# ScalarE scales the last activations, VectorE multiplies them in pairs, and the throwaway matmuls at the end get shorter

## The chip, the cores and the metric

The kernel runs on one core of one Trainium2 chip. The metric is the device time of one execution in microseconds (us), as a median over runs. Three runs of the kernel before took 3034.40, 3034.72 and 3034.74 us.

## The reference

The reference runs one transformer block on 512 tokens of 1024 features, and then two layers of a second block on 528 tokens (16 of them are meta tokens that the output leaves out). All of it is float32. The change touches only the last step, the norm at the very end:

```python
def rmsnorm(x, g):
    xf = x.astype(jnp.float32)
    y = xf * lax.rsqrt(jnp.mean(xf * xf, axis=-1, keepdims=True) + EPS)
    return (y * g.astype(jnp.float32)).astype(x.dtype)

# end of second_block, after the two layers (each ends in a swiglu added with factor 0.5)
    h = rmsnorm(h, final_norm)
    return h[:, N_META:]
```

So an output element is x times a number of its token (the inverse root of the token's mean square) times a weight of its feature.

## The kernel before, in words

Activations lie with the features on the 128 partitions: `xT` holds eight tiles of 128 features by 528 tokens, of which the last stage uses 512. Every matrix product is made of float32r halves: ScalarE copies a weight tile to `w_hi` (`split_hi`), VectorE takes the rest into `w_lo` (`split_lo`), TensorE multiplies high by high, high by low and low by high. `d_next(d)` is this step for unit d + 2 of the last product of a feed-forward stage; the stage has 28 units, 0 to 27, and each `d_next(d)` waits until TensorE has finished unit d.

The last stage, `ffn2(1, 1)`, works two output tiles at a time. Tiles 6 and 7 close in units 26 and 27. After each of them VectorE runs `d_final(s)`: it scales the product out of PSUM (L2221), adds it to `xT` (L2224), squares the new tile (L2226), and for tile 6 adds the square to `sumsq` (L2231). Then comes VectorE's `d_next(26 + s)`, a split (L1550) of a weight tile that nothing multiplies any more. ScalarE has its own `d_next(26)` and `d_next(27)` (L825), whose results are not used either; they wait for the end of units 26 and 27.

The norm then goes from engine to engine:

- TensorE, `sum_tokens`: multiplies `sumsq` by a column of ones (L2679) to sum over features, runs throwaway products (`keep_busy`, L2705), and sums the square of tile 7 (L2679) as soon as VectorE has it.
- ScalarE, `token_root` (L830): the root of the mean square, a 128x4 tile. It is the only work of ScalarE after `d_next(27)`. Its square root needs a table load, which ScalarE does ahead of the wait for the sums.
- VectorE, `token_inverse` (L1556): the reciprocal of that tile.
- TensorE, one more throwaway product (`keep_busy(1)`, L2705) and then `spread` (L2698): it turns the 128x4 tile into a 128x512 tile in PSUM bank 4, with the token's factor on every partition.
- VectorE (L2641): for each tile k, `h_spare = xT * weight * factor` in one instruction of 128x512, eight of them.
- SyncE (L732): waits for `y_out` to reach k + 1, and issues the store of tile k, 256 KB each, eight of them. Then it waits for all to land.

Each engine runs its own instructions in the order in which they are written; the engines meet only through semaphores. `y_weighted` is a semaphore that an earlier norm has brought to 8. `h_spare` shares its memory with `h_lo`, which nothing reads any more at the end.

Of the kernel before, what the change touches and what calls it, by code (L numbers as in the profile page):

```python
# [9 lines left out]
ACT = mybir.ActivationFunctionType  # L10
ALU = mybir.AluOpType
# [3 lines left out]
P = 128  # L15
DM = 1024
KT = DM // P
SEQ = 512
# [20 lines left out]
LAYERS = 2  # L39
# [48 lines left out]
N_GAINS = 4 + 3 * LAYERS + 1  # L88
# [28 lines left out]
def program(nc, x_d, meta_d, stream_d, params_d, const1_d, const2_d, bias_lhs_d, bias_rhs_d, scratch, out_d):  # L117
    ctx = ExitStack()
    with ctx:
        def alloc(stack, name, shape, dt=F32):  # L120
            return stack.enter_context(nc.sbuf_tensor(name, shape, dt))

        def sem(name):
            return ctx.enter_context(nc.semaphore(name))


        xT = alloc(ctx, "xT", [P, KT, T2])
# [7 lines left out]
        with ExitStack() as s:  # L135
            h_spare = alloc(s, "h_spare", [P, KT, T2])
# [12 lines left out]
        params = alloc(ctx, "params", [P, N_PARAMS])  # L149
# [8 lines left out]
        warm = alloc(ctx, "warm", [P, 2])  # L158
# [8 lines left out]
        def par(name):  # L167
            a, n = PARAMS[name]
            return params[:, a:a + n]

        gain = par("gain").rearrange("p (n k) -> p n k", k=KT)
# [3 lines left out]
        ident, ones, eps = par("ident"), par("ones"), par("eps")  # L175
# [99 lines left out]
        ps = ctx.enter_context(nc.psum_tensor("ps", [P, 8, 512], F32))  # L275
# [6 lines left out]
        slot_free = [sem("slot_free0"), sem("slot_free1")]  # L282
# [7 lines left out]
        sumsq_done, stat_ps, std_done = sem("sumsq_done"), sem("stat_ps"), sem("std_done")  # L290
        inverse_done, spread_done = sem("inverse_done"), sem("spread_done")
        x_new, h_hi_done, h_lo_done = sem("x_new"), sem("h_hi_done"), sem("h_lo_done")
        y_weighted = sem("y_weighted")
# [43 lines left out]
        y_out, y_sent = sem("y_out"), sem("y_sent")  # L337
# [15 lines left out]
        def halves(ap, n):  # L353

            return ap.rearrange("p (a n) -> p a n", a=1 if n == T1 else 2)
# [9 lines left out]
        def spreads(r):  # L365

            return {1: 1, 3: 2}.get(r, 3)
# [9 lines left out]
        def following(half, s):  # L377

            return half + 1, s
# [136 lines left out]
        def ffn2_base(which, L):  # L516

            return (U_B2 // 2 + RING_LAYER // 2 * L + which * (RING_FF2 + N_MIX + KT) // 2,
                    G_B2 // 2 + GROUPS_LAYER // 2 * L + which * (GROUPS_FF2 + KT) // 2,
                    FF1_TILES + FF2_TILES * (2 * L + which))  # L520
# [41 lines left out]
        def d_landed(which, L, p):  # L562

            return landed(which, L, N_WIN // 2 + p - 1, 1)
# [5 lines left out]
        def d_kind(d):  # L570

            return D_ORDER[d // 7][d % 7] if d >= 7 else "plain"
# [21 lines left out]
        def d_mixed(kind):  # L594

            return w_mix[:, D_MIXED[kind], :].rearrange("p a n -> p (a n)")
# [223 lines left out]
        def _(act):  # L820
            def split_hi(half, s, n=KT * P):

                act.wait_ge(w_arrived[s], 16 * half + 16)
                wait(act, unit_done, 2 * half + s - 1)
                nc.scalar.activation(w_hi[:, s, 0:n], w_raw[:, s, 0:n], ACT.Copy).then_inc(hi_done, 1)  # L825

            def token_root(r):

                act.wait_ge(stat_ps, r + 1)
                nc.scalar.activation(root, ps[:, 4, 0:NBLK], ACT.Sqrt, bias=eps, scale=1.0 / DM).then_inc(std_done, 1)  # L830

            def stat_root(r, n):

                nc.scalar.activation(warm[:, 1:2], eps, ACT.Sqrt)
                act.wait_ge(stat_ps, r + 1)
                nc.scalar.activation(halves(std[:, 0:n], n), bank(stat_bank(r), n), ACT.Sqrt, bias=eps,
                                     scale=1.0 / DM).then_inc(std_done, 1)
# [312 lines left out]
            def ffn2(which, L):  # L1150
# [133 lines left out]
                q = 3 + 3 * L + 2 * which  # L1284
# [63 lines left out]
                if which == 1 and L < LAYERS - 1:  # L1348
                    plain_h(0, L + 1, range(KH))
                    split_hi(*following(ffn2_base(0, L + 1)[0], 0))  # L1350
                if (which, L) == (1, LAYERS - 1):
                    token_root(q + 2)
                else:
                    stat_root(q + 2, n_tok)
# [189 lines left out]
        def _(dve):  # L1544
            V = nc.vector

            def split_lo(half, s, n=KT * P):

                dve.wait_ge(hi_done, 2 * half + s + 1)
                V.tensor_tensor(w_lo[:, s, 0:n], w_raw[:, s, 0:n], w_hi[:, s, 0:n].bitcast(F32), ALU.subtract  # L1550
                                ).then_inc(lo_done, 1)
# [450 lines left out]
            def ffn2(which, L):  # L2002
# [5 lines left out]
                r = halves(rstd[:, 0:n_tok], n_tok)  # L2008
# [148 lines left out]
                q = 3 + 3 * L + 2 * which  # L2157
# [23 lines left out]
                def d_next(d):  # L2181
                    kind = d_kind(d + 2) if d + 2 < N_DOWN else "plain"
                    if kind not in D_MIXED:
                        split_lo(*following(u0 + FF2_TILES + d // 2, d % 2), BLK if d in (3, 4) else KT * P)
                        return
                    dve.wait_ge(hi_done, down + d + 3)
                    V.tensor_tensor(w_lo[:, d % 2, :], d_mixed(kind), w_hi[:, d % 2, :].bitcast(F32), ALU.subtract
                                    ).then_inc(lo_done, 1)
                    if kind == "A":
                        dve.drain()  # L2190
                        dve.wait_ge(s1_in[1], d_landed(which, L, (d + 2) // 7))
                        V.tensor_tensor(w_mix[:, 1, :], w_mix[:, 0, :], w_mix[:, 1, :], ALU.add)
                        dve.drain()
                        V.tensor_tensor(w_mix[:, 2, :], w_mix[:, 1, :], w_mix[:, 2, :], ALU.add).then_inc(win_sum, 1)
# [10 lines left out]
                final = (which, L) == (1, LAYERS - 1)  # L2205
# [28 lines left out]
                def d_out(p, s, between=None, then=None):  # L2234
                    y = tmp[:, 2, 0:n_tok]
                    base = d_banks(which, L, p)[s]
                    step = V.tensor_tensor(y.rearrange("p (a n) -> p a n", a=2), ps[:, base:base + 2, 0:hn],
                                           cp[:, 2 * s:2 * s + 2, :], ALU.add)
                    if p < D_PAIRS:
                        step.then_inc(slot_free[s], 1)  # L2240
                    if between is not None:
                        between()
                    dve.drain()
                    V.tensor_tensor(y, y, rstd[:, 0:n_tok], ALU.mult)
                    dve.drain()
                    take(2 * p + s, y, inc=p == D_PAIRS, then=then)
# [41 lines left out]
                def ended(d):  # L2288
                    dve.drain()
                    dve.wait_ge(unit_done, down + d + 1)  # L2290
# [38 lines left out]
                for s in range(2):  # L2329
                    ended(26 + s)  # L2330
                    if final:
                        d_final(s)
                    else:
                        d_out(3, s)
                    d_next(26 + s)
                if which == 1 and L < LAYERS - 1:
                    t_early(0, L + 1)
                if (which, L) == (1, LAYERS - 1):
# [298 lines left out]
                ffn2(1, L)  # L2637

            dve.wait_ge(spread_done, spreads(4 + 3 * LAYERS))
            for k in range(KT):  # L2640
                V.scalar_tensor_tensor(h_spare[:, k, 0:SEQ], xT[:, k, 0:SEQ], gain[:, N_GAINS - 1, k:k + 1],  # L2641
                                       ps[:, 4, :], ALU.mult, ALU.mult).then_inc(y_out, 1)


        @block.tensor
        def _(pe):
            T = nc.tensor
# [27 lines left out]
            def sum_tokens(r):  # L2675

                def token_sums(src, first):
                    for c in range(NBLK):
                        last = T.matmul(ps[:, 4, c:c + 1], src[:, c * P:(c + 1) * P], ones[:, 0:1],  # L2679
                                        start=first and c == 0, stop=not first, skip_group_check=True)  # L2680
                    return last

                pe.wait_ge(sumsq_done, KT * (r + 1) - 1)
                token_sums(sumsq, True)
                keep_busy({1: 0, 3: 1}.get(r, 2))
                if r == 1:
                    pe.wait_ge(sq_tile, 2 * KT)
                else:
                    pe.wait_ge(sumsq_done, KT * (r + 1))
                token_sums(tmp[:, 3, :], False).then_inc(stat_ps, 1)  # L2690
                if r == 1:
                    pe.sem_inc(sumsq_done, 1)
# [6 lines left out]
                                    start=True, stop=True)  # L2699
                last.then_inc(spread_done, 1)  # L2700

            def keep_busy(count):

                for _ in range(count):
                    T.matmul(ps[:, 7, :], ones, params[:, 0:512], start=True, stop=True)  # L2705

            def carry():

# [62 lines left out]
            for u, k in [(u, k) for u in range(2) for k in range(KT)]:  # L2771
                pe.wait_ge(lo_done, u + 1)
                pe.wait_ge(h_lo_done, k + 1)
                for r, (w, x) in enumerate(((w_hi, h_hi), (w_hi, h_lo), (w_lo, h_hi))):
                    last = T.matmul(ps[:, 6 + u, :], w[:, u, k * P:(k + 1) * P], x[:, k, 0:SEQ],
                                    start=k == 0 and r == 0, stop=k == KT - 1 and r == 2)
# [4 lines left out]
            for p in range(2):  # L2781
                last = T.matmul(ps[0:N_BIAS, p, 0:N_DIST // 2], bias_lhs, bias_rhs[:, p * N_DIST // 2:(p + 1) * N_DIST // 2],
                                start=True, stop=True)
# [189 lines left out]
            for u, ks in ((0, range(0, 7)), (1, range(0, 3)), (0, range(7, 8)), (1, range(3, 8))):  # L2973
                pe.wait_ge(lo_done, U_OUT1 + u + 1)
                for k in ks:
                    merged(k)
                    for r, (w, x) in enumerate(((w_hi, m_hi), (w_hi, m_lo), (w_lo, m_hi))):
                        last = T.matmul(ps[:, 2 * u, :], w[:, u, k * P:(k + 1) * P], x[:, k, :],
                                        start=k == 0 and r == 0, stop=k == KT - 1 and r == 2)
# [488 lines left out]
                mixer(L)  # L3468
                ffn2(1, L)
            sum_tokens(4 + 3 * LAYERS)  # L3470
            keep_busy(1)
            spread(4 + 3 * LAYERS)


# [175 lines left out]
```

## Time and profile before

| | |
|---|---|
| median of three runs | 3034.72 us |
| the profiled execution, its own time | 3034.21 us |
| span of its trace | 3032.5 us |
| outside the span | 1.75 us |
| TensorE busy | 3017.9 us (100%) |
| VectorE busy | 2123.2 us (70%) |
| ScalarE busy | 1450.8 us (48%) |
| last product of the last stage ends | 3019.2 us |
| last product of the norm ends | 3024.5 us |
| last VectorE instruction ends | 3029.9 us |

TensorE is busy up to the last product, so nearly all of the span is TensorE's. The change lies in the last 13 us. There the engines take turns, and what counts is which wait ends last. The profiled execution took 0.51 us less than the median.

### The profile page before, as it was taken

What the parts mean: (1) busy time and instruction counts of PE and PEld (TensorE: products, weight loads), DVE (VectorE), ACT (ScalarE), POOL (GpSimd) and SP (SyncE); (2) the same over time, 40 slices, a digit from 0 to 9 for tenths busy, and PEclk for the clock granted to TensorE, in tenths of its full rate; (3) what the DMA queues carried; (4) which work ended last, traced back from release to release, by engine and by line L of the source; (5) the groups of instructions that cost most, each with busy time, mean ns of one, the idle gap of its engine ahead of it and who ended that gap; (6) DMA issues with size and microseconds to landing.
All of it is one profiled execution on the core that took longest, in us unless ns stands there. A gap on an engine that the chain in (4) does not pass through costs nothing.

```text
span 3032.5 us, 55694 instructions
## 1 busy us (share of the span) xinstructions
PE 3017.9 (100%) x20562; PEld 2759.3 (91%) x20562; DVE 2123.2 (70%) x3141; ACT 1450.8 (48%) x2555; POOL 190.2 (6%) x237
## 2 busy tenths in 40 slices
PE   9999999999999999999999999999999999999998
PEld 7778887888888899999999999999999999989998
DVE  5545645773576488877667788868887776778876
ACT  4454424442343365534752555535554465255542
POOL 1000000000000011100000011001110000001100
PEclk9999999999999999999999999999999999999999
DMA  4111322222222267533221477336753321257734
GB/s 162 63 63 63 105 95 101 97 90 97 97 90 97 83 175 177 145 118 102 67 64 58 140 179 183 105 112 170 176 156 112 105 70 64 71 145 189 176 105 125
DMA packets 131033, 347.94 MB, mean 115 GB/s; under 512 B 14798, under 2 KB 16334, under 8 KB 130752
## 3 DMA queue, kind: packets, MB, share of 16 engines
q1 hardware_dynamic: 103536, 292.34, 28.6%
q0 software_dynamic: 27056, 53.16, 10.4%
q8 instruction: 107, 1.75, 0.2%
q14 instruction: 46, 0.38, 0.0%
q10 hardware_dynamic: 288, 0.31, 0.0%
HBM read 343.58 MB, written 2.17 MB: 114 GB/s over the span
## 4 chain that ended last, share of the span: by engine, by line
PE 79%; issue 16%; DVE 3%; ACT 1%; POOL 1%; DVEq 1%; DMA 0%; POOLq 0%; SPq 0%; ACTq 0%
PE ps L2661 25%; PE ps L2797 10%; PE ps L3073 9%; PE ps L3070 9%; PE ps L3071 8%; PE ps L3139 6%; PE ps L3428 3%; PE ps L2814 1%; PE ps L3121 1%; PE ps L3122 1%; PE ps L3123 1%; PE ps L2882 1%; PE ps L3206 1%; DVE w_lo L1550 0%; PE ps L2870 0%
## 5 line engine op out<-in xcount | busy, mean ns | idle before, releaser
L825 ACT ACTIVATE w_hi<-w_raw 128x1024 fp32r<-128x1024 f32 (+1 forms) x325 | 340.5, 1048 | 577.3 <-PE ps L2661 262.8
L1550 DVE TENSOR_TENSOR w_lo<-w_raw,w_hi 128x1024 fp32r<-128x1024 f32 (+1 forms) x333 | 402.7, 1209 | 204.2 <-ACT w_hi L825 197.8
L2661 PE MATMUL ps<-h_hi,w_hi 128*128 128x512 f32 (+1 forms) x832 | 274.5, 358 | 0.8 <-DVE w_lo L1550 0.5
L2661 PE MATMUL ps<-h_lo,w_hi 128*128 128x512 f32 (+1 forms) x832 | 273.7, 357 | 0.0
L2661 PE MATMUL ps<-h_hi,w_lo 128*128 128x512 f32 (+1 forms) x832 | 272.6, 356 | 0.0
L3206 PE MATMUL ps<-h_hi,w_hi 128*128 128x264 f32 (+1 forms) x864 | 253.8, 294 | 0.4 <-DVE mix L2373 0.3
L3206 PE MATMUL ps<-h_hi,w_lo 128*128 128x264 f32 (+1 forms) x864 | 245.1, 284 | 0.0
L3206 PE MATMUL ps<-h_lo,w_hi 128*128 128x264 f32 (+1 forms) x864 | 244.6, 283 | 0.0
L1191 ACT ACTIVATE h_spare<-ps 128x264 f32<-128x264 f32 (+1 forms) x304 | 118.3, 389 | 134.3 <-PE ps L3073 134.0
L3073 PE MATMUL ps<-t_hi,w_lo 128*128 128x264 f32 (+1 forms) x608 | 173.2, 285 | 0.0
L3073 PE MATMUL ps<-h_hi,w_lo 128*128 128x264 f32 (+1 forms) x608 | 173.1, 285 | 0.0
L3071 PE MATMUL ps<-t_lo,w_hi 128*128 128x264 f32 (+1 forms) x608 | 172.6, 284 | 0.0
L3206 PEld LDWEIGHTS ps<-h_hi,w_hi 128*128 128x128 f32 x864 | 162.6, 188 | 10.9 <-issue 7.9
L3070 PE MATMUL ps<-t_hi,wx_hi 128*128 128x264 f32 (+1 forms) x608 | 171.9, 283 | 0.7 <-DVE wx_lo L2035 0.7
L3070 PE MATMUL ps<-h_hi,w_hi 128*128 128x264 f32 (+1 forms) x608 | 172.5, 284 | 0.0
L3070 PE MATMUL ps<-t_hi,w_hi 128*128 128x264 f32 (+1 forms) x608 | 172.4, 284 | 0.0
L2661 PEld LDWEIGHTS ps<-h_hi,w_hi 128*128 128x128 f32 x832 | 147.3, 188 | 27.5 <-DVE w_lo L1550 1.5
L3073 PE MATMUL ps<-t_hi,wx_lo 128*128 128x264 f32 (+1 forms) x608 | 172.1, 283 | 0.0
L3071 PE MATMUL ps<-h_lo,w_hi 128*128 128x264 f32 (+1 forms) x608 | 171.9, 283 | 0.0
L3071 PE MATMUL ps<-t_lo,wx_hi 128*128 128x264 f32 (+1 forms) x608 | 171.5, 282 | 0.0
L2661 PE MATMUL ps<-f_lo,w_hi 128*128 128x512 f32 (+1 forms) x564 | 171.5, 342 | 0.0
L2661 PE MATMUL ps<-f_hi,w_hi 128*128 128x512 f32 (+1 forms) x564 | 171.2, 341 | 0.0
(491 smaller groups left out, 8692.9 us busy)
## 6 DMA issues: line engine op xcount, KB each, us to landing
w_raw<-in_stream SPq DMA_DIRECT2D x384, 512.0 KB, 3.3
s_raw<-in_stream SPq DMA_DIRECT2D x152, 256.0 KB, 4.3
s_raw<-in_stream POOLq DMA_DIRECT2D x152, 256.0 KB, 4.1
tmp<-in_stream SPq DMA_DIRECT2D x76, 256.0 KB, 4.9
w_raw<-in_stream SPq DMA_DIRECT2D x32, 256.0 KB, 2.6
w_mix<-in_stream SPq DMA_DIRECT2D x24, 256.0 KB, 3.4
w_mix<-in_stream SPq DMA_DIRECT2D x12, 512.0 KB, 4.7
w_mix<-in_stream POOLq DMA_DIRECT2D x24, 256.0 KB, 4.7
```

The costliest lines, as they stand in the source:

```text
L825: nc.scalar.activation(w_hi[:, s, 0:n], w_raw[:, s, 0:n], ACT.Copy).then_inc(hi_done, 1)
L1191: nc.scalar.activation(copies[:, slot, :], ps[:, bank_no, 0:hn], ACT.Copy, scale=scale).then_inc(copied, 1)
L1550: V.tensor_tensor(w_lo[:, s, 0:n], w_raw[:, s, 0:n], w_hi[:, s, 0:n].bitcast(F32), ALU.subtract).then_inc(lo_done, 1)
L2661: last = T.matmul(out[:, p, :], w[:, s, j * P:(j + 1) * P], x[:, k, c0:c1], start=start and j == 0 and r == 0, stop=stop and j == len(ks) ...
L2797: last = T.matmul(out, w[:, s, k * P:(k + 1) * P], x[:, k, 0:SEQ], start=k == 0 and r == 0, stop=k == KT - 1 and r == 2)
L2814: last = T.matmul(ps[:, b0 + br, :], w[:, s, k * P:(k + 1) * P], x[:, k, :], start=k == group[0] and r == 0, stop=k == group[-1] and r == 2)
L3070: T.matmul(ps[:, out, 0:hn], w_up[:, c], x_up[:, k0 + j, cols], start=start and j == 0, stop=False, skip_group_check=shared)
L3071: T.matmul(ps[:, out, 0:hn], w_up[:, c], x_low[:, k0 + j, cols], start=False, stop=False, skip_group_check=shared)
L3073: last = T.matmul(ps[:, out, 0:hn], w_low[:, c], x_up[:, k0 + j, cols], start=False, stop=stop and j == KH - 1, skip_group_check=shared)
L3139: last = T.matmul(ps[:, number[name], 0:hn], w[:, d % 2, c], x[:, k, cols], start=name not in begun, stop=ends and r == 2 and D_CLOSE[p][n ...
L3206: last = T.matmul(out, w[:, s, k * P:(k + 1) * P], x[:, k, cols], start=k == 0 and r == 0, stop=k == KT - 1 and r == 2)
L3428: last = T.matmul(bank((6, 0)[s], n_out)[:, p, :], w[:, s, k * P:(k + 1) * P], x[:, k % 4, c0:c1], start=first and k == ks[0] and r == 0, ...
```

## The change

Four edits, all at the end of the kernel.

1. ScalarE, between its `d_next(27)` and `token_root`: a small square root (128x1), and then eight activations that write `h_spare[k] = xT[k] * weight[k]` as 128x512 tiles. Each has a wait ahead of it: tiles 0 to 6 for `sumsq_done`, tile 7 for `slot_free[1]`, which VectorE raises at L2224. Each raises `y_weighted`.
2. VectorE no longer runs `d_next(27)` in the last stage.
3. VectorE waits for `y_weighted` to reach 16, and multiplies `h_spare` in place by the factor, two tiles (128x1024) in one instruction; each raises `y_out` by 2. There are four of them.
4. TensorE: in the last `sum_tokens` the throwaway products between the two sums are one of 512 columns and one of 256 instead of two of 512; the one ahead of `spread` has 256 columns instead of 512.

```diff
                 if (which, L) == (1, LAYERS - 1):
+                    nc.scalar.activation(warm[:, 1:2], eps, ACT.Sqrt)
+                    for k in range(KT):
+                        if k < KT - 1:
+                            act.wait_ge(sumsq_done, KT * (q + 2) + k + 1)
+                        else:
+                            act.wait_ge(slot_free[1], ffn2_base(0, LAYERS)[1])
+                        nc.scalar.activation(h_spare[:, k, 0:SEQ], xT[:, k, 0:SEQ], ACT.Identity,
+                                             scale=gain[:, N_GAINS - 1, k:k + 1]).then_inc(y_weighted, 1)
                     token_root(q + 2)
...
-                    d_next(26 + s)
+                    if not (final and s):
+                        d_next(26 + s)
...
             dve.wait_ge(spread_done, spreads(4 + 3 * LAYERS))
-            for k in range(KT):
-                V.scalar_tensor_tensor(h_spare[:, k, 0:SEQ], xT[:, k, 0:SEQ], gain[:, N_GAINS - 1, k:k + 1],
-                                       ps[:, 4, :], ALU.mult, ALU.mult).then_inc(y_out, 1)
+            dve.wait_ge(y_weighted, 2 * KT)
+            for k in range(0, KT, 2):
+                y = h_spare[:, k:k + 2, 0:SEQ]
+                V.tensor_tensor(y, y, ps[:, 4:5, :].broadcast_to([P, 2, SEQ]), ALU.mult).then_inc(y_out, 2)
...
-                keep_busy({1: 0, 3: 1}.get(r, 2))
+                keep_busy({1: 0}.get(r, 1))
+                if r == 4 + 3 * LAYERS:
+                    keep_busy(1, 256)
...
-            def keep_busy(count):
+            def keep_busy(count, n=512):
 
                 for _ in range(count):
-                    T.matmul(ps[:, 7, :], ones, params[:, 0:512], start=True, stop=True)
+                    T.matmul(ps[:, 7, 0:n], ones, params[:, 0:n], start=True, stop=True)
...
             sum_tokens(4 + 3 * LAYERS)
-            keep_busy(1)
+            keep_busy(1, 256)
             spread(4 + 3 * LAYERS)
```

## Rows read from the trace of the kernel before

**Rows 1.** The chain that ended last, 3005 to 3033: start us, us, what.
```profile
3021.84 0.79 PE ps L2679 x8
...
3023.59 0.91 PE ps L2698 x8
...
3024.52 0.75 DVE h_spare L2641
```

**Rows 2.** Timeline of ScalarE, 3013 to 3033: start us, us, instruction [idle before <-releaser].
```profile
3019.32 1.06 ACT L825 ACTIVATE w_hi<-w_raw 128x1024 fp32r<-128x1024 f32 x1 [4.61 <-PE ps L3139]
3020.40 1.28 ACT L830 ACT_TABLE_LOAD   x1
3022.66 0.26 ACT L830 ACTIVATE norm_work<-ps,params 128x4 f32<-128x4 f32 x1 [0.98 <-PE ps L2679]
```

**Rows 3.** Timeline of VectorE, 2995 to 3034.
```profile
3020.82 0.69 DVE L2226 TENSOR_TENSOR tmp<-xT 128x512 f32<-128x512 f32 x1
3021.43 1.22 DVE L1550 TENSOR_TENSOR w_lo<-w_raw,w_hi 128x1024 fp32r<-128x1024 f32 x1
...
3024.52 5.36 DVE L2641 SCALAR_TENSOR_TENSOR h_spare<-xT,params,ps 128x512 f32<-128x512 f32 x8 [1.38 <-PE ps L2698]
```

**Rows 4.** Timelines of TensorE's products and weight loads (PEld), 3017 to 3034.
```profile
3021.68 0.95 PE L2679 MATMUL ps<-params,tmp 128*128 128x1 f32 x8
...
3023.43 1.05 PE L2698 MATMUL ps<-params,norm_work 128*128 128x128 f32 x8
...
3021.56 0.97 PEld L2679 LDWEIGHTS ps<-params,tmp 128*128 128x128 f32 x8 [0.55 <-DVE tmp L2226]
...
3023.19 1.10 PEld L2698 LDWEIGHTS ps<-params,norm_work 128*128 128x128 f32 x8 [0.43 <-DVE norm_work L1556]
```

**Rows 5.** Timeline of ScalarE, 2680 to 2700: table load and four scaled tiles.
```profile
2684.91 1.28 ACT L1260 ACT_TABLE_LOAD   x1
...
2686.31 2.55 ACT L1133 ACTIVATE f<-xT,params 128x512 f32<-128x512 f32 x4
2688.77 1.04 ACT L825 ACTIVATE w_hi<-w_raw 128x1024 fp32r<-128x1024 f32 x1
```

**Rows 6.** Timeline of ScalarE, 1375 to 1400: scaled tiles with waits between them.
```profile
1394.69 3.86 ACT L841 ACTIVATE h_hi<-xT,params 128x528 fp32r<-128x528 f32 x6
```

**Rows 7.** Timeline of ScalarE, 1028 to 1062: an earlier norm.
```profile
1040.78 0.20 ACT L1124 ACTIVATE warm<-params 128x1 f32<-128x1 f32 x1
1043.90 1.06 ACT L825 ACTIVATE w_hi<-w_raw 128x1024 fp32r<-128x1024 f32 x1 [2.92 <-PE ps L2661]
1045.34 0.72 ACT L1111 ACTIVATE y_ffn<-y_ffn,params 128x512 f32<-128x512 f32 x1 [0.39 <-DVE tmp L1948]
1046.45 0.26 ACT L830 ACTIVATE norm_work<-ps,params 128x4 f32<-128x4 f32 x1 [0.39 <-PE ps L2679]
```

**Rows 8.** Timeline of VectorE, 503 to 506: a product of two tiles with PSUM.
```profile
504.38 1.22 DVE L1619 TENSOR_TENSOR y_merge<-y_merge,ps 128x1024 f32<-128x1024 f32 x1 [0.45 <-PE ps L2698]
```

**Rows 9.** SyncE's timelines, 2995 to 3034, and the landing time of L732.
```profile
3025.36 4.87 SPq L732 DMA_DIRECT2D out<-h_spare  x8
...
3029.90 0.33 SPq L732 DMA_DIRECT2D out<-h_spare  x1
...
DMA to landing us min/median/max: 2.1/2.1/2.2
```

**Rows 10.** Stretches: engines' busy us, PEclk, share of the DMA engines, GB/s.
```profile
3024.50:3029.00 4.50, 0.00 (x0) 0.00 (x0) 4.48 (x7) 0.00 (x0) 0.00 (x0) 1.00 0.64 242
...
3029.20:3029.40 0.20, 0.00 (x0) 0.00 (x0) 0.20 (x2) 0.00 (x0) 0.00 (x0) 0.53 1.00 379
...
3026.20:3026.40 0.20, 0.00 (x0) 0.00 (x0) 0.20 (x1) 0.00 (x0) 0.00 (x0) 1.00 0.96 369
...
3031.60:3031.80 0.20, 0.00 (x0) 0.00 (x0) 0.00 (x0) 0.00 (x0) 0.00 (x0) 0.50 0.08 21
```

**Rows 11.** The throwaway products at the kernel's start: ns min/median/max of one.
```profile
L2770 PE MATMUL ps<-norm_work x12: 592/593/1220, 1.6 to 8.1; 128*128 128x512 f32 x12
```

## The prediction

> **What bounds the kernel now.** The page's first part has TensorE busy for 3017.9 of 3032.5 us, so up to the last product at 3019.2 nothing outside TensorE counts, and the change touches nothing before that point. I therefore read only the last 13 us: first the chain that ended last, then each engine's timeline there, then the stretches for the clock and the DMA engines.
>
> The chain shows a relay without a second runner. The sums of the last square take TensorE to 3022.63 (3021.84 + 0.79) [rows 1]. ScalarE takes the root at 3022.66 [rows 2], VectorE inverts it, TensorE spreads it by 3024.50 [rows 1, 4], and VectorE starts its eight products at 3024.52 [rows 3]. Call that last instant T. From the root's start to T there are 1.86 us; from T to the end of the span 7.94 us. In the last part the stores matter: SyncE issues the first at 3025.36, 0.84 after T, the last at 3029.90, and each lands 2.1 us after its issue [rows 9]. The DMA engines run at a share of about 1.0 from 3026.2 to 3031.6 [rows 10], 5.4 us for 2.1 MB. So the stores keep pace with VectorE (one tile each (5.36 - 0.75) / 7 = 0.66 us) but have nothing to spare.
>
> The reader should look most of all at ScalarE. It idles 4.61 us before 3019.32 and has 0.98 us of idleness before the root [rows 2]. The first gap is on the wrong side of `d_next(27)`, which waits for unit 27. An engine runs its instructions in order, so work that is written behind `d_next(27)` can't use that gap.
>
> **ScalarE, the step that decides.** Eight scaled tiles now stand between `d_next(27)` and the root. All their waits are for things done by 3020.72 (L2224 of tile 7 ends ahead of L2226's start at 3020.82 [rows 3]), so they hold nothing up. What the engine does: the copy ends at 3020.38, the table load starts at 3020.40 as before [rows 2]. In the same pattern of load, small activation and scaled 128x512 tiles earlier in the trace, the first tile starts 2686.31 - 2684.91 = 1.40 us after the load, and the instruction behind four tiles starts at 2688.77, so a tile takes (2688.77 - 2686.31) / 4 = 0.615 from start to start [rows 5]. Hence the first tile at 3021.80, and behind eight of them, 8 x 0.615 = 4.92 later, the root at 3026.72 instead of 3022.66, **+4.06 us**.
>
> Bounds: a wait between two tiles could spoil their overlap. The row with such waits, already met, has six tiles of 528 columns in 3.86 us; with 0.72 for one alone [rows 7] that is (3.86 - 0.72) / 5 = 0.63 from start to start [rows 6], so I allow 0.0 to +0.1 us for that. The other end, a tile at no overlap with 0.72 and a gap of 0.03, would give +1.0, and I keep it for the outer edge of the range only. A second table load between root and scaled tile is not to be had: in an earlier norm the same order (small root, copy, scaled tile, root) runs with no load between 1040.78 and 1046.45 [rows 7].
>
> One rule of the skill is worth weighing, though the sum doesn't need it. The trace's load takes 1.28 us and the next activation starts 1.29 us after the load did. The Trainium skill ("ScalarE: Activation LUTs", "What ACT_TABLE_LOAD costs") gives about 2.66 us for a switch, a drain of about 1.38 included. By that the first tile would start about 1.4 us later and the whole would end about 1.4 us later; the trace's row is for this same sequence, and I follow it. The same page ("Rules for kernel authors") says to use VectorE, not ScalarE, for a multiplication, which speaks against the change: here VectorE's instruction does both multiplications of a tile in 0.66 us [rows 3], and the split version pays 0.61 on ScalarE and 0.57 on VectorE for it.
>
> **The rest of the relay.** Root to T took 1.86 us. One piece gets shorter: the spread's first weight load starts at 3023.19, but its first product at 3023.43, 0.24 later, since the throwaway product was still running; in the undisturbed case the distance is 3021.68 - 3021.56 = 0.12 [rows 4]. The throwaway now ends long before, so 0.12 is won, whatever its length: 1.74 us, and T = 3026.72 + 1.74 = 3028.46, **+3.94 us** in all. Bounds for this piece: 0 to -0.15.
>
> **Edits at nothing.** The shorter throwaways between the sums: the second sum's weight load starts at 3021.56, just behind VectorE's square (ends 3021.51) [rows 3, 4], so the square and not the throwaway set it; and the root no longer waits for the sums at all, since these are ready 4 us before it. The removed split on VectorE (1.22 us from 3021.43 [rows 3]) ended before the reciprocal at 3022.96 and would end even longer before the one at about 3027.0. Both would be worth 0.0 to 0.4 us only if ScalarE were not late. VectorE's new wait for `y_weighted` is met when ScalarE's last tile is done, before the root even starts; queued behind it are only the four products.
>
> **The tail.** Before, a tile every 0.66 us. A product of 128x1024 with PSUM takes 1.22 [rows 8]; with the overlap of 0.09 that the eight show (0.75 - 0.66), four take 1.22 + 3 x 1.13 = 4.61 instead of 5.36 us. But the first store can be issued only after a whole pair: T + 1.22 + 0.09 = T + 1.31, where it was T + 0.84, 0.47 later. What is late next is then the DMA engines. If their 5.4 us at share 1.0 [rows 10] are as fast as they go, every later instant moves with the first store and the tail is +0.47 (7.94 becomes 8.41). If they could go faster, the last store decides: issued at T + 4.61 + 0.09 + 0.33 (the second of its pair) = T + 5.03, against 3029.90 - 3024.52 = T + 5.38, so -0.35. I take +0.47, since the share of 1.0 is the nearer row, and keep -0.35.
>
> **The clock.** TensorE now idles from the end of the throwaway (about 3023.1) to the spread's load, 3026.72 + 0.53 = 3027.25: some 4.1 us. In the trace it idles from 3024.5, and the granted clock is 1.00 up to 3029.0 and falls in the stretch from 3029.2 [rows 10], 4.7 us later. So I take it as still at 2.4 GHz, but with little to spare. At 1.2 GHz a pass of the throwaways at the kernel's start takes up to 1220 ns against 592 [rows 11]; the spread's 1.05 us [rows 4] would become at most 2.1, so the price is +0.9 to +1.05.
>
> **Sum.** +3.94 (root and relay) + 0.47 (tail) = +4.41 us. Against the profiled execution: span 3032.5 + 4.4 = 3036.9, with 1.7 us around it 3034.21 + 4.41 = 3038.62. That execution was 0.51 below the median, so I forecast 3034.72 + 4.41 = **3039.1 us**, +0.14%.
>
> **Rivals.**
>
> 1. *The scaled tiles are hidden* (0.07). For it: ScalarE is idle 4.61 us before unit 27 ends, long enough for seven tiles, and all but tile 7 are ready. The root would stay at 3022.66, and the time be 3034.72 - 0.12 and then -0.35 to +0.47: 3034.2 to 3035.1. Against it: the order in the code.
> 2. *The clock falls in the new idle time* (0.15). It decides once the idle stretch of 4.1 us is enough, for which the trace has one case at 4.7; what TensorE does just before is also lighter now. 3039.1 + 0.9 to 1.05 = 3040.1.
> 3. *Slower by more than 0.2%: the square root and the scaled tiles don't share a table* (0.04). Then ScalarE loads again before the first tile and again before the root, 2 x 1.28 = +2.56: 3041.7 us. It decides from the first load between L830 and a scaled tile; rows 7 have none, so the chance is small.
> 4. *The stores are not the limit* (0.15): 3039.1 - 0.82 = 3038.3.
>
> The forecast itself has 0.55; 0.04 is left for shifts outside the end of the kernel, half to each side.
>
> **How the numbers follow.** 0.2% is about 6.1 us, about what a measurement of this kernel can tell from no change: 3028.7 to 3040.8 counts as no change. The forecast and rivals 1, 2 and 4 lie within it. Slower takes rival 3, half of the rest and a small part of rival 2 with unspoiled bounds on top (+1.0 for the lost overlap): 0.08. Faster takes the other half of the rest: 0.02. The range from 3037.5 to 3040.5 holds the forecast with its bounds and rivals 2 and 4, 0.85.
>
> **What would show it.** After: ScalarE has eight scaled tiles 0.62 apart from 3021.8, and the root near 3026.7 with ScalarE itself as what came before, not TensorE; the sums end at 3022.6 or a little before with nobody waiting for them; the spread's load and first product are 0.12 apart; VectorE's four products start near 3028.5, 1.13 apart; the first two stores go out 1.3 us after that; the DMA engines stay at share 1.0 for 5.4 us; the span is near 3036.9. The prediction is wrong if the root is still released by TensorE's sums, if a table load stands between the scaled tiles and the root, or if the granted clock is 0.50 during the spread.

## The result, and the profile after

The changed kernel takes 3039.78 us (median of 22 runs, 3038.93 to 3040.46), the kernel before 3034.33 us (22 runs beside them, 3033.72 to 3035.03). The ratio is 1.0018, with an interval of 1.0012 to 1.0023: 5.45 us slower, which is clear of the noise but below the 0.2% (6.1 us) that the prediction set as the bound for a change. The forecast was 4.41 us. The profiled execution took 3039.39 us, 5.18 more than that of before.

All of the difference lies behind the last product of the feed-forward stage. ScalarE's timeline, 3018 to 3038 (start us, us, instruction [idle before <-releaser]), answers to [rows 2]:

```profile
3019.22 1.06 ACT L825 ACTIVATE w_hi<-w_raw 128x1024 fp32r<-128x1024 f32 x1 [4.61 <-PE ps L3151]
3020.29 1.28 ACT L1352 ACT_TABLE_LOAD   x1
3021.59 0.20 ACT L1352 ACTIVATE warm<-params 128x1 f32<-128x1 f32 x1
3021.69 4.99 ACT L1358 ACTIVATE h_spare<-xT,params 128x512 f32<-128x512 f32 x8
3026.59 0.24 ACT L830 ACTIVATE norm_work<-ps,params 128x4 f32<-128x4 f32 x1
```

The root (L830) has no wait of its own any more: it comes right behind the eight scaled tiles, which come right behind the table load. Before, it stood at 3022.66 and had waited 0.98 us for TensorE's sums. The rest of the relay, VectorE's and TensorE's timelines after, against [rows 3] and [rows 4]:

```profile
3019.16 0.69 DVE L2229 TENSOR_TENSOR tmp<-ps,rstd 128x512 f32<-128x512 f32 x1 [1.34 <-PE ps L3151]
...
3026.86 0.18 DVE L1564 RECIPROCAL norm_work<-norm_work 128x4 f32<-128x4 f32 x1 [5.47 <-ACT norm_work L830]
3029.26 4.61 DVE L2652 TENSOR_TENSOR h_spare<-h_spare,ps 128x1024 f32<-128x1024 f32 x4 [2.23 <-PE ps L2710]
```

```profile
3021.45 1.05 PE L2689 MATMUL ps<-params,tmp 128*128 128x1 f32 x8
3022.37 0.68 PE L2717 MATMUL ps<-params 128*128 128x256 f32 x2
3027.09 2.08 PE L2710 MATMUL ps<-params,norm_work 128*128 128x128 f32 x8 [4.05 <-DVE norm_work L1564]
```

Two things stand there. TensorE idles 4.05 us ahead of the spread, and the spread (L2710) takes 2.08 us where L2698 took 1.05. The stretches tell why: the column before the last two is the granted clock, which falls from 1.00 (2.4 GHz) to 0.50 (1.2 GHz) at about 3026.4, while TensorE idles. This is not peculiar to one execution: averaged over a run, the granted clock is 0.998 in all 22 runs of this kernel, and 0.999 in all 11 runs of the variant below (bridge) whose trace has the spread at 2.4 GHz.

```profile
3025.00:3026.00 1.00, 0.00 (x0) 0.00 (x0) 0.00 (x0) 1.00 (x3) 0.00 (x0) 1.00 0.00 0
3026.00:3027.00 1.00, 0.00 (x0) 0.00 (x0) 0.14 (x1) 0.83 (x3) 0.00 (x0) 0.68 0.00 0
...
3027.00:3029.00 2.00, 1.91 (x8) 1.78 (x8) 0.04 (x1) 0.00 (x0) 0.00 (x0) 0.50 0.00 0
```

Last the stores: SyncE's timeline, the stretch in which the DMA engines are full (share 1.03), and the time from issue to landing. They answer to [rows 9] and [rows 10].

```profile
3030.58 4.40 SPq L732 DMA_DIRECT2D out<-h_spare  x8
```

```profile
3031.60:3036.80 5.20, 0.00 (x0) 0.00 (x0) 2.28 (x3) 0.00 (x0) 0.00 (x0) 0.50 1.03 390
...
DMA to landing us min/median/max: 2.1/2.6/2.9
```

The first line is the time of the eight stores' issues; they start 1.32 us after VectorE's first product, where it was 0.84 before. The four products end at 3033.87, 4.61 us after the first started, but a store now takes up to 2.9 us to land, where all took 2.1 to 2.2 before: the stores queue up behind full DMA engines.

For the comparison of many kernels it helps to cut the end in two. A is the start of VectorE's product for tile 7 (L2221 before, L2229 after), which TensorE's last unit releases; T is the start of VectorE's first product with the spread factor; the tail runs from T to the end of the span.

| kernel | root - A | T - A | tail | A to end | median us (runs) |
|---|---|---|---|---|---|
| before | 3.39 | 5.25 | 7.94 | 13.19 | 3034.33 (22) |
| changed | 7.43 | 10.10 | 8.41 | 18.52 | 3039.78 (22) |
| old_throwaways | 7.43 | 10.10 | 8.42 | 18.52 | 3039.79 (11) |
| bridge | 7.44 | 9.19 | 8.41 | 17.60 | 3038.79 (11) |
| root_first | 3.39 | 5.17 | 8.41 | 13.58 | 3034.72 (11) |
| hidden_pairs | 3.38 | 5.17 | 8.42 | 13.59 | 3034.75 (11) |
| hidden_singles | 3.39 | 5.11 | 7.89 | 13.00 | 3034.48 (11) |
| throwaways_only | 3.38 | 5.11 | 7.93 | 13.04 | 3034.26 (11) |
| four_hidden | 4.98 | 6.74 | 8.41 | 15.15 | 3036.71 (11) |
| early_store | 3.39 | 5.11 | 7.92 | 13.03 | 3034.51 (11) |

The kernel before took 3034.57 us beside the first four experiments and 3034.41 us beside the last four (33 runs each). The interval of each ratio is about 0.1% wide to either side, so a difference of 1 us or less between two experiments is read from the traces, and the medians only have to agree with it. They do, within 0.4 us. Each row of the table rests on one trace; the changed kernel was traced twice more, and T - A was 10.11 in both.

### The profile page after: what moved, and what is told of

It is laid out like the page before. It is cut to its first block, busy times and chain, and to the rows that moved or that the text cites. A ratio compares the mean times of both kernels' runs of the same rounds, so it can differ in the third digit from the quotient of the medians.

```text
span 3037.7 us, 55699 instructions
## 1 busy us (share of the span) xinstructions
PE 3018.4 (99%) x20562; PEld 2760.4 (91%) x20562; DVE 2121.5 (70%) x3136; ACT 1456.8 (48%) x2564; POOL 190.7 (6%) x237
## 4 chain that ended last, share of the span: by engine, by line
PE 79%; issue 16%; DVE 3%; ACT 1%; DVEq 1%; POOL 1%; POOLq 0%; DMA 0%; ACTq 0%; SPq 0%
PE ps L2671 25%; PE ps L2809 10%; PE ps L3085 9%; PE ps L3082 9%; PE ps L3083 8%; PE ps L3151 6%; PE ps L3440 3%; PE ps L2826 1%; PE ps L3133 1%; PE ps L3134 1%; PE ps L3135 1%; PE ps L2894 1%; PE ps L3218 1%; DVE w_lo L1558 0%; PE ps L2882 0%
```

## The experiments

**old_throwaways.** The fourth edit undone, the other three kept:

```diff
-                keep_busy({1: 0}.get(r, 1))
-                if r == 4 + 3 * LAYERS:
-                    keep_busy(1, 256)
+                keep_busy({1: 0, 3: 1}.get(r, 2))
...
             sum_tokens(4 + 3 * LAYERS)
-            keep_busy(1, 256)
+            keep_busy(1)
```

> The changed kernel with its fourth edit undone: the throwaway products are those of before (two of 512 columns between the sums, one of 512 ahead of the spread). Theory (the idle time behind the eight scaled tiles makes the clock fall): TensorE still idles some 3.6 us ahead of the spread, the granted clock falls before the spread, the spread takes about 2.1 us, and the time stays at 3039.8 us, within 0.3. Rival (the shorter throwaways made the clock fall): it holds through the spread, which takes 1.05 us, and the time is 3038.9 us.

3039.79 us, ratio to before 1.0017 (1.0008 to 1.0026). TensorE's timeline of this kernel:

```profile
3022.50 1.10 PE L2715 MATMUL ps<-params 128*128 128x512 f32 x2
3027.22 2.07 PE L2708 MATMUL ps<-params,norm_work 128*128 128x128 f32 x8 [3.61 <-DVE norm_work L1564]
```

```profile
3026.00:3027.00 1.00, 0.00 (x0) 0.00 (x0) 0.02 (x1) 0.95 (x3) 0.00 (x0) 0.50 0.00 0
```

The throwaways are of full length, the idle time is 3.61 us, the granted clock is 0.50 already in the stretch ahead of the spread, and the spread still takes 2.07. The shorter throwaways are not what lowered the clock.

**bridge.** The changed kernel, with TensorE kept at work through ScalarE's eight tiles:

```diff
             sum_tokens(4 + 3 * LAYERS)
-            keep_busy(1, 256)
+            keep_busy(5)
             spread(4 + 3 * LAYERS)
```

> The changed kernel with five throwaway products of 512 columns ahead of the spread instead of one of 256 columns; they run until about 3026.6, so that TensorE hardly idles while ScalarE scales its eight tiles. Theory (of the added 5.2 us, 0.9 are the fallen clock and about 4 are ScalarE's tiles ahead of the root): the clock holds, the spread takes 1.05 us, the time is 3038.8 us, within 0.3. Rival (the spread is slow for another reason, such as ScalarE's writes at the same time): it still takes 2.1 us and the time stays at 3039.8 us.

3038.79 us, ratio 1.0015 (1.0006 to 1.0024). TensorE's timeline:

```profile
3022.72 4.54 PE L2717 MATMUL ps<-params 128*128 128x512 f32 x10
3027.45 1.16 PE L2710 MATMUL ps<-params,norm_work 128*128 128x128 f32 x8 [0.19 <-DVE norm_work L1564]
```

The two stretches that hold the spread, with the granted clock at 1.00:

```profile
3027.00:3028.00 1.00, 0.81 (x6) 0.55 (x5) 0.18 (x1) 0.18 (x2) 0.00 (x0) 1.00 0.00 0
3028.00:3029.00 1.00, 0.61 (x6) 0.41 (x4) 0.30 (x1) 0.00 (x0) 0.00 (x0) 1.00 0.00 0
```

With the idle time gone the spread is back at 1.16 us, T - A is 0.91 shorter, and the median is 1.0 lower than that of old_throwaways beside it. ScalarE's writes are the same in both kernels and end ahead of the spread (at 3026.68 in the changed kernel, where the spread starts at 3027.09), so they are not what slows it. Of the loss against the kernel before, 4.41 us are left from A to the end: 4.05 by which the root is late, 0.47 in the tail, less 0.11 in the relay.

**root_first.** The same eight scaled tiles on ScalarE, but behind the root; VectorE waits for two tiles at a time:

```diff
                     nc.scalar.activation(warm[:, 1:2], eps, ACT.Sqrt)
+                    token_root(q + 2)
                     for k in range(KT):
...
-                    token_root(q + 2)
...
-            dve.wait_ge(y_weighted, 2 * KT)
             for k in range(0, KT, 2):
+                dve.wait_ge(y_weighted, KT + k + 2)
```

> The changed kernel with ScalarE's root ahead of the eight scaled tiles instead of behind them, and with VectorE waiting for the two tiles of each pair instead of all eight. ScalarE does the same work. Theory (only the place ahead of the root costs): the root is at 3022.6, the first pair's product starts about 3024.4, ScalarE keeps ahead of VectorE and the stores, the clock holds, and the time is 3034.7 us, within 0.4 (0.5 above before, for the later first store). Rival (eight scaled tiles on ScalarE cost the end wherever they stand, for their traffic or because VectorE must wait for them): 3036 us or more.

3034.72 us, ratio 1.0001 (0.9992 to 1.0010), against 3034.57 for before beside it. ScalarE's and VectorE's timelines:

```profile
3022.40 0.26 ACT L830 ACTIVATE norm_work<-ps,params 128x4 f32<-128x4 f32 x1 [0.76 <-PE ps L2689]
3022.56 5.00 ACT L1359 ACTIVATE h_spare<-xT,params 128x512 f32<-128x512 f32 x8
...
3024.18 4.70 DVE L2652 TENSOR_TENSOR h_spare<-h_spare,ps 128x1024 f32<-128x1024 f32 x4 [1.31 <-PE ps L2710]
```

ScalarE does exactly as much as in the changed kernel, and 5 us are back. ScalarE runs only just ahead: VectorE's four products take 4.70 us instead of 4.61. So ScalarE's work costs the end next to nothing by itself; what costs is the stretch by which it pushes the root back, and the clock that falls meanwhile. The root waits for TensorE again. Against the kernel before, 0.39 us are left from A to the end: 0.47 in the tail, less 0.08 ahead of T.

**hidden_pairs.** Tiles 0 to 6 in ScalarE's idle time, behind `d_next(26)`; `d_next(27)` of ScalarE is dropped, and only tile 7 is scaled ahead of the root:

```diff
-                        d_next(d)
+                        if not (last and d == N_DOWN - 1):
+                            d_next(d)
+                        if last and d == N_DOWN - 2:
+                            nc.scalar.activation(warm[:, 1:2], eps, ACT.Sqrt)
+                            for k in range(KT - 1):
+                                act.wait_ge(sumsq_done, KT * (q + 2) + k + 1)
+                                nc.scalar.activation(h_spare[:, k, 0:SEQ], xT[:, k, 0:SEQ], ACT.Identity,
+                                                     scale=gain[:, N_GAINS - 1, k:k + 1]).then_inc(y_weighted, 1)
...
```

The part left out replaces the square root and the eight tiles behind `d_next(27)` by tile 7 alone, with its wait.

> The changed kernel with ScalarE's tiles 0 to 6 in its idle time behind d_next(26), ahead of the end of unit 27; its d_next(27), whose result nothing uses, is dropped; only tile 7 stands ahead of the root. VectorE's pairs stay. Theory (the pairs delay the first store by 0.47 us and the DMA engines are the limit behind it): root at 3022.6, T about 3024.4, tail 8.4 us, and the time is 3034.7 us, within 0.4. Rival (the stores aren't the limit, so that pairs end the tail earlier by 0.35 us): 3033.9 us.

3034.75 us, ratio 1.0001 (0.9992 to 1.0010). ScalarE's timeline:

```profile
3014.64 1.28 ACT L1343 ACT_TABLE_LOAD   x1
3015.93 0.20 ACT L1343 ACTIVATE warm<-params 128x1 f32<-128x1 f32 x1
3016.04 4.39 ACT L1346 ACTIVATE h_spare<-xT,params 128x512 f32<-128x512 f32 x7
3020.66 0.72 ACT L1360 ACTIVATE h_spare<-xT,params 128x512 f32<-128x512 f32 x1 [0.23 <-DVE xT L2234]
3022.55 0.26 ACT L830 ACTIVATE norm_work<-ps,params 128x4 f32<-128x4 f32 x1 [1.17 <-PE ps L2691]
```

This is the first rival of the prediction made real: the tiles are hidden and the root is where it was. It still isn't faster than before, since the pairs keep the tail at 8.42 us against 7.94. T - A fell by 0.08 and the tail rose by 0.48. Two things were changed at once here, the place of the tiles and the dropped copy of `d_next(27)`, and no run keeps the copy. It need not have mattered: before, it ended at 3020.38 ([rows 2]), and tile 7 is released only at about 3020.6.

**hidden_singles.** As hidden_pairs, with single tiles on VectorE:

```diff
-            for k in range(0, KT, 2):
-                y = h_spare[:, k:k + 2, 0:SEQ]
-                V.tensor_tensor(y, y, ps[:, 4:5, :].broadcast_to([P, 2, SEQ]), ALU.mult).then_inc(y_out, 2)
+            for k in range(KT):
+                y = h_spare[:, k, 0:SEQ]
+                V.tensor_tensor(y, y, ps[:, 4, :], ALU.mult).then_inc(y_out, 1)
```

> As hidden_pairs (ScalarE's tiles 0 to 6 in its idle time, no d_next(27) on ScalarE), but VectorE multiplies eight single tiles instead of four pairs. Theory (the stores are the limit from the first one on, so what counts is when the first is issued): first store 0.8 us after T as before, its eight products take 0.60 each instead of 0.66 and win nothing, the tail is about 7.9 us instead of 8.4, and the time is 3034.3 us, within 0.3 (hidden_pairs gave 3034.75). Rival (VectorE's pace set the tail before): the tail falls to 7.5 us, 3033.9 us.

3034.48 us, ratio 1.0000 (0.9991 to 1.0009). VectorE's and SyncE's timelines and the landing time:

```profile
3025.02 4.87 DVE L2654 TENSOR_TENSOR h_spare<-h_spare,ps 128x512 f32<-128x512 f32 x8 [1.25 <-PE ps L2712]
3025.81 4.45 SPq L732 DMA_DIRECT2D out<-h_spare  x8
...
DMA to landing us min/median/max: 2.1/2.4/2.6
```

VectorE is 0.49 us faster over the eight tiles than in [rows 3] (5.36), the first store goes out 0.79 after T instead of 0.84, and the tail is 7.89 us instead of 7.94. The gain of 0.05 is that of the first store; VectorE's own 0.49 turn into queueing, up to 2.6 us to landing. The stores were the limit already before. T - A is 5.11 here without VectorE's split, and 5.11 in throwaways_only with it, so the removed split is worth nothing.

**throwaways_only.** The fourth edit alone, on the kernel before:

```diff
-                keep_busy({1: 0, 3: 1}.get(r, 2))
+                keep_busy({1: 0}.get(r, 1))
+                if r == 4 + 3 * LAYERS:
+                    keep_busy(1, 256)
...
             sum_tokens(4 + 3 * LAYERS)
-            keep_busy(1)
+            keep_busy(1, 256)
```

> The kernel before with the fourth edit alone (shorter throwaway products). Theory (only the one ahead of the spread stood in the way, by 0.05 to 0.12 us): the spread's first product follows its weight load by nothing more than in other places, T comes 0.1 us earlier after the last product of unit 27, the tail stays 7.9 us, and the time is that of before, less 0.1: 3034.5 us, within 0.3. Rival (shorter throwaways cost the clock, since TensorE does less ahead of the norm): the spread takes about 2.1 us and the time is 3035.4 us.

3034.26 us, ratio 0.9999 (0.9990 to 1.0008). Weight loads and products of the spread:

```profile
3022.94 0.97 PEld L2700 LDWEIGHTS ps<-params,norm_work 128*128 128x128 f32 x8 [0.43 <-DVE norm_work L1556]
```

```profile
3022.94 1.16 PE L2700 MATMUL ps<-params,norm_work 128*128 128x128 f32 x8
```

T - A is 5.11 instead of 5.25. The clock holds through the spread: the trace has its fall at 3025.9, and the spread, 1.16 us, ends at 3024.1. The 0.14 us show in the one trace of each kernel, but the medians (3034.26 and 3034.41 beside it) can't tell them from nothing.

**four_hidden.** Tiles 0 to 3 are scaled behind ScalarE's `d_next(26)`, and only 4 to 7 behind `d_next(27)` and ahead of the root:

```diff
                             d_next(d)
+                        if last and d == N_DOWN - 2:
+                            for k in range(4):
+                                act.wait_ge(sumsq_done, KT * (q + 2) + k + 1)
+                                nc.scalar.activation(h_spare[:, k, 0:SEQ], xT[:, k, 0:SEQ], ACT.Identity,
+                                                     scale=gain[:, N_GAINS - 1, k:k + 1]).then_inc(y_weighted, 1)
...
-                    for k in range(KT):
+                    for k in range(4, KT):
```

> The changed kernel with tiles 0 to 3 scaled behind ScalarE's d_next(26), in its idle time, and only tiles 4 to 7 behind d_next(27) and ahead of the root. Theory (each tile ahead of the root costs its 0.615 us, and the clock falls only with the long idle time): root 2.46 us earlier than in the changed kernel, TensorE idles some 1.6 us ahead of the spread, the clock holds, spread 1.05 us, and the time is 3036.5 us, within 0.4. Rival (the clock falls in this idle time too): 3037.4 us.

3036.71 us, ratio 1.0007 (0.9998 to 1.0016). ScalarE's and TensorE's timelines:

```profile
3022.37 2.54 ACT L1363 ACTIVATE h_spare<-xT,params 128x512 f32<-128x512 f32 x4
3024.82 0.24 ACT L830 ACTIVATE norm_work<-ps,params 128x4 f32<-128x4 f32 x1
```

```profile
3025.33 1.16 PE L2715 MATMUL ps<-params,norm_work 128*128 128x128 f32 x8 [1.60 <-DVE norm_work L1569]
```

```profile
3025.00:3026.00 1.00, 0.67 (x6) 0.67 (x7) 0.18 (x1) 0.06 (x1) 0.00 (x0) 1.00 0.00 0
3026.00:3027.00 1.00, 0.49 (x5) 0.29 (x3) 0.42 (x1) 0.00 (x0) 0.00 (x0) 1.00 0.00 0
```

Four tiles fewer move the root by 7.43 - 4.98 = 2.45 us, or 0.61 each, and in this trace the clock holds over 1.60 us of idleness and through the spread. It need not always: one of the eleven runs, the longest (3038.09 us), has a mean granted clock of 0.998, where the other ten (3035.92 to 3037.32) have 0.999. That points to a fall before the spread's end in that run, which was not traced.

**early_store.** As hidden_singles, with the first tile in two halves:

```diff
-            for k in range(KT):
-                y = h_spare[:, k, 0:SEQ]
-                V.tensor_tensor(y, y, ps[:, 4, :], ALU.mult).then_inc(y_out, 1)
+            for k, c in [(0, slice(0, 256)), (0, slice(256, SEQ))] + [(k, slice(0, SEQ)) for k in range(1, KT)]:
+                y = h_spare[:, k, c]
+                V.tensor_tensor(y, y, ps[:, 4, c], ALU.mult).then_inc(y_out, 1)
```

SyncE issues its stores over the same nine pieces.

> As hidden_singles, with the first tile in two halves of 256 columns, each multiplied and stored by itself (128 KB each), so that the first store is issued some 0.5 us after T instead of 0.8. Theory (the first store's time sets the end, the DMA engines being full behind it): the tail is 7.6 us and the time is 3034.0 us, within 0.3, 0.3 below hidden_singles. Rival (rows half as long, 1 KB, or one more store, cost what is won): as hidden_singles, 3034.3 us.

3034.51 us, ratio 1.0000 (0.9991 to 1.0009); this was my miss. Stretches of this kernel, with the share of the DMA engines ahead of the GB/s:

```profile
3027.00:3027.20 0.20, 0.00 (x0) 0.00 (x0) 0.20 (x1) 0.00 (x0) 0.00 (x0) 1.00 0.83 292
3027.20:3032.60 5.40, 0.00 (x0) 0.00 (x0) 3.38 (x6) 0.00 (x0) 0.00 (x0) 0.63 1.00 373
3032.60:3032.80 0.20, 0.00 (x0) 0.00 (x0) 0.00 (x0) 0.00 (x0) 0.00 (x0) 0.50 0.38 133
```

By estimates from the shares of the first and the last stretch, data flows from about 3027.03, T + 1.39, while hidden_singles begins at about T + 1.66. But it flows for about 5.65 us, at 373 GB/s in the full stretch, instead of about 5.4 us at 392, and the tail is 7.92, no better than 7.89. Whether the shorter rows or the ninth store cost this was not tried apart.

**after_again and after_third.** The changed kernel twice more, for the clock alone.

> The changed kernel once more, for one look at when the granted clock falls. Theory (its fall isn't tied to the instructions: 1.3 to 4.7 us behind TensorE's last product in the traces so far, against an idle time of 4.05 us here): most executions have it fall before the spread, at another place than 3.3 us behind the last product; the spread takes 2.1 us and the span from VectorE's L2229 to T is 10.1 us. Rival (the fall is tied to the program): it falls at 3.3 us again.

> The changed kernel a third time, as after_again. If the clock happens to hold through the spread in this one, the spread takes 1.05 us and L2229 to T is 9.2 us.

3039.64 and 3039.70 us in one execution each. The spread takes 2.08 us in both, T - A is 10.11. The stretch of after_again in which the clock falls, just ahead of the spread's load at 3027.35:

```profile
3026.00:3027.00 1.00, 0.00 (x0) 0.00 (x0) 0.00 (x0) 1.00 (x3) 0.00 (x0) 1.00 0.00 0
3027.00:3028.00 1.00, 0.65 (x3) 0.65 (x4) 0.18 (x1) 0.08 (x1) 0.00 (x0) 0.51 0.00 0
```

It falls 3.7 us behind TensorE's last product there, 3.4 in after_third and 3.3 in the first trace, so the rival (3.3 again) did not come true. The traces' records of the granted clock show more. The clock rises to 2.4 GHz near the kernel's start, 5.56 us into the span in the first trace, 6.22 in after_again and 6.02 in after_third, and the fall lies 3020.80 us behind this rise in all three. So the fall sits at a fixed distance from the rise here, and what varied is where the rise lay in the program.

## Why the prediction was right, and where it was not

It was right in sign and range, and the largest term of its sum, the root behind ScalarE's tiles, is what the runs show. But it had named three signs of being wrong, and one of them came true: the granted clock was 0.50 during the spread. The rise was 5.45 us, not 4.41. That the forecast time, 3039.1, missed by only 0.65 is partly luck, since the three runs that it started from (median 3034.72) lay 0.39 above the median of the 22. The range held the time because it had been drawn to hold the rival of the falling clock as well. Step by step:

- *Eight scaled tiles ahead of the root, +4.06.* Measured 7.43 - 3.39 = +4.04 from A to the root. root_first shows that it is the place and not the work, and four_hidden that each tile ahead of the root costs its 0.61.
- *A first tile 1.40 after the load starts, and 0.615 per tile.* Measured 1.40 (3021.69 - 3020.29), and (3026.59 - 3021.69) / 8 = 0.61. The waits between the tiles cost nothing, and no second table load appears. The load cost 1.28 us, and the next activation started 0.02 behind it. The 2.66 us that the Trainium skill ("ScalarE: Activation LUTs", "What ACT_TABLE_LOAD costs") gives for a switch would, as an estimate, have put the root near 3028. This case's trace doesn't agree with it: the root stood at 3026.59.
- *The relay from root to T, 1.74.* With the clock up it is 1.72 to 1.79 us in the seven kernels with the shorter throwaways or the bridge; before it was 1.86. The spread's load and first product were not 0.12 apart, as the prediction said they would be, but start together, with a spread of 1.16 us instead of 1.05; the piece won is 0.07 to 0.14 us all the same.
- *The clock holds.* **This step failed.** The relay from root to T took 2.67 us in the changed kernel, 0.93 more than forecast, all of it in the spread. The prediction gave this case 0.15 and priced it at 0.9 to 1.05; the price was right and the choice was not. It rested on one trace in which the clock fell 4.7 us behind the last product, and read that distance as a time over which the clock holds. The traces of the experiments show that this distance varies much from kernel to kernel: it is 4.7 us before, 3.3 in the changed kernel, 2.2 in old_throwaways, 2.1 in root_first and 1.3 in four_hidden (where it fell only after the spread and didn't matter). One trace was no ground for taking the clock as still up after 4.1 us.
- *The tail, +0.47.* Measured 8.41 - 7.94 = +0.47, in all six kernels with pairs, with the clock at either level. hidden_singles takes it away again.
- *Edits at nothing.* The shorter throwaways changed nothing while ScalarE was late, as foreseen: T - A is 10.10 with and without them. The removed split was not undone by itself there; VectorE idles 5.47 us ahead of the reciprocal in the changed kernel, so there was room for its 1.22. With the root in its old place, throwaways_only gives 0.14 in all.

The sum in the prediction's own terms: 4.04 (root) - 0.12 (relay) + 0.93 (clock) + 0.47 (tail) = 5.32 us (relay and clock are measured together, as 2.67 - 1.86 = 0.81; the 0.12 is the forecast's share), against 18.52 - 13.19 = 5.33 from A to the end in the two traces, and 5.45 between the medians.

None of the versions is faster than the kernel before by more than the noise. throwaways_only, early_store and hidden_singles are 0.15, 0.16 and 0.19 us shorter from A to the end, far below what the medians tell.

## What to carry to other kernels

Work moved to an idle engine is free only where nothing that stands behind it, in that engine's own order, is made late by it. Here seven tiles cost nothing ahead of the wait for the last product, eight cost next to nothing behind the root, and the same eight cost 4 us between that wait and the root. Ask then what the moved work makes idle: a delay on ScalarE left TensorE idle, its clock fell, and the next product paid 0.9 us more. Don't read from one trace how long the clock will hold. And where stores are the limit, look at when the first one goes out: a faster engine with larger pieces sent it 0.47 us later, and VectorE's speed ended up in the queue. Smaller pieces are no sure cure, since the half tiles of early_store started the stores sooner and won nothing.

## What was not expected of the hardware

- The time from TensorE's last product to the fall of the granted clock was 1.3 to 4.7 us over the twelve traces, and so it is a poor quantity to forecast with. Measured from the rise of the clock near the kernel's start, the fall came after 3020.80 us in nine traces and after 3024.21 us in the other three (before, bridge, hidden_pairs); no other value appears. The rise itself lay 4.6 to 7.8 us into the span, and it differed between executions of one kernel too: 5.56, 6.22 and 6.02 for the changed one. The twelve throwaway products at the kernel's start bear the rise out: they take 7.09 us before, 7.37 in the first trace of the changed kernel and 7.70 in after_again, each later microsecond at 1.2 GHz adding half of one. What TensorE does at the end has a part in it too: in bridge, which differs from the changed kernel only by its throwaways, TensorE was at work 3020.80 us behind the rise, and the clock stayed up. Before and in hidden_pairs it stayed up at that point as well, though TensorE had been idle for 1.3 and 1.2 us; what decides between the two values stays open.
- The same, unchanged, part of the program reaches A at 3019.01 in root_first and at 3020.53 in early_store, 1.52 us apart. Two thirds of the offset are there early: VectorE's split near 102 us starts at 101.62 in root_first and at 102.64 in early_store. This is about as large as the range of the runs of one kernel (3033.72 to 3035.03), and the reason to measure the end from A and not from the span's start. What makes it was not looked into.
